# Spectrum combination in a hybrid block: its second half moved from GpSimd to VectorE, behind a later convolution

## Chip, cores and metric

One core of a Trainium2 chip runs the whole program. The metric is the device time of one execution in microseconds (us); lower is better. In the rows PE is TensorE, PEld its weight loads, DVE VectorE, ACT ScalarE, POOL GpSimd, SP SyncE; SPq and ACTq are the queues on which SP and ACT issue DMAs.

## What is computed

The reference is a two-layer block: a state-space model and a Hyena long convolution side by side in layer 0, windowed attention in layer 1, with a gated feed-forward in each. The change touches only the Hyena operator of layer 0:

```python
def long_conv(u, k):
    L = u.shape[1]
    uf = jnp.fft.rfft(u.astype(jnp.float32), n=2 * L, axis=1)
    kf = jnp.fft.rfft(k, n=2 * L, axis=0)
    return jnp.fft.irfft(uf * kf[None], n=2 * L, axis=1)[:, :L]

def hyena_op(hp, conv_w, conv_b, filt, bias):
    hp = conv_centred(hp, conv_w, conv_b)
    x0, x1, v = jnp.split(hp, 3, axis=-1)
    u = (x1 * v).astype(jnp.float32)
    k = hyena_filter(hp.shape[1], *filt)
    y = long_conv(u, k) + bias.astype(jnp.float32) * u
    return (x0.astype(jnp.float32) * y).astype(hp.dtype)
```

There are 1024 channels and 768 tokens (512 latent, 256 context). `uf * kf` is a complex product: four real products for each frequency, joined by an addition and a subtraction.

## The kernel before

**Engines and queues.** The program is written out engine by engine. Each engine works through its own list in order, and semaphores (`wait_ge`, `then_inc`) tie the lists together. There is no planner: the order of the Python calls is the order on the engine.

**Weights.** The matmuls run on numbers split in a high and a low part. A weight job is a 128 x 2048 tile in two halves b = 0 and 1, loaded by SP into one of three slots. For each half DVE makes the high part (`next_high`, then `split_high`, line 1606, tile weights_hi), POOL subtracts it to make the low part (`low`, line 2122, tile weights_lo), and PE then does 48 matmuls with it (`tiles`, lines 513, 514 and 518). PE can't start a half before its low part is there. Load n waits until PE has used the slot.

**Stage uv** (eight steps, n = 0 to 7) makes x1 and v, 128 channels a step. For each half, PE's block goes to PSUM, ACT copies it with the middle tap (line 1262), DVE adds the two side taps (`conv`, line 1707), and DVE casts the next weights (line 1606). Then POOL multiplies the two (`product`, line 2150) and PE transposes the result in the next step. In steps 4, 5 and 6 PE also transforms the first half of the channels to frequencies: one `spectrum` call (line 728, 8 matmuls, or 4 in step 6) behind the second block, then the modulation matmuls `ada` (line 580), then the second `spectrum` call, which waits for `u_sum`. That semaphore comes from DVE's `spectrum_sums` (lines 1716 and 1717). In step 7 there is no such call; six calls for the second half of the channels follow in one run.

**The spectrum step** is done six times (0 to 5: two halves of the channels by three groups of frequencies). DVE's `spectrum_products` (lines 1729 to 1733) writes the products into the buffer N4 and back into KS, the filter's spectrum. POOL's `spectrum_parts(n, True)` (lines 2160 to 2163) joins them in N4 by four instructions of 128 x 512 and signals `p_half`; `spectrum_parts(n, False)` (line 2168) makes the sum and the difference of N4 into KS by four more and signals `p_ready`. There is one N4, so `spectrum_products(n)` waits for `p_ready` n:

```python
if n:
    dve.wait_ge(p_ready, n)
...
pool.wait_ge(p_half, n + 1)
for odd, op in ((0, ALU.add), (1, ALU.subtract)):
    for at, k in enumerate((low_f, up)):
        ins = TT(KS[:, odd, k, cols], N4[:, at, :], N4[:, 2 + at, :], op)
ins.then_inc(p_ready, 1)
```

Steps 0 to 2 are begun by DVE at the end of uv steps 4 to 6, and done by POOL at the start of its uv steps 5 to 7. Steps 3 to 5 come after uv, on DVE: sums, products 3, sums, products 4, `x0_conv(0, 0)`, products 5, `x0_conv(0, 1)`.

**Stage x0** (four steps) is a projection like uv. `x0_conv(n, b)` is the convolution of block b and then `next_high`, the cast of the weights that PE wants in the next step. Between its blocks PE does the inverse transforms (`inverse(j)`, lines 781 and 782). `inverse(0)` waits for `p_ready` 3 and `inverse(4)` for `p_ready` 6; `inverse(j)` for larger j also waits for `gate(j - 1)` on DVE (line 1757), which stands behind `x0_conv`. ACT's z blocks wait for `p_ready` 6 as well.

Of the kernel before, what the change touches and what calls it, by code (L numbers as in the profile page):

```python
# [162 lines left out]
def build_kernel(nc, A, out):  # L163
    f32 = mybir.dt.float32
    f32r = mybir.dt.float32r
    ALU = mybir.AluOpType
# [3 lines left out]
    with ctx:  # L170
# [77 lines left out]
        KS = region(0, 2, 6, D)  # L248
# [1288 lines left out]
        def _(dve):  # L1537
# [154 lines left out]
            def next_high(gs, i, b):  # L1692

                if gs[-1] + 1 < len(JOBS):
                    dve.wait_ge(blocks_done, along([2 * g + 1 + b for g in gs], i))
                    split_high([SPLIT[NTH[g] + 1] for g in gs], i, b)
# [15 lines left out]
            def spectrum_sums(m, v, bank):  # L1712

                dve.wait_ge(u_even, m + 1)
                total, diff = (v[1], v[2]) if m % 2 else (v[0], v[3])
                TT(total, diff, PS[:, bank + 1, :], ALU.add)
                TT(diff, diff, PS[:, bank + 1, :], ALU.subtract).then_inc(u_sum, 1)

            def spectrum_products(n, v):

                c, f = divmod(n, 3)
                low_f, up = (f, f + 2) if f < 2 else (4, 5)
                cols = slice(512 * c, 512 * c + 512)
                dve.wait_ge(u_sum, 2 * n + 2)
                if n:
                    dve.wait_ge(p_ready, n)
                both = lambda x: x.unsqueeze(1).broadcast_to([P, 2, 512])
                k0, k1 = KS[:, :, low_f, cols], KS[:, :, up, cols]
                TT(N4[:, 0:2, :], both(v[0]), k0, ALU.mult)
                TT(N4[:, 3, :], v[2], KS[:, 0, up, cols], ALU.mult)  # L1730
                ch.link(TT(N4[:, 2, :], v[2], KS[:, 1, up, cols], ALU.mult))
                TT(k0, both(v[1]), k0, ALU.mult)
                TT(k1, both(v[3]), k1, ALU.mult).then_inc(u_prod, 1)

            for n in range(8):
                gs = [AT["uv"] + 3 * n]
                for b in range(2):
                    conv(gs, 0, b, "hcw", 24, lambda nm, o: dvec(nm, o + 8 + 8 * b, n), 2 * n + b + 1)
                    next_high(gs, 0, b)
                if 4 <= n < 7:  # L1740
                    for j in range(2):
                        spectrum_sums(2 * n - 8 + j, US[0], 4)
                    spectrum_products(n - 4, US[0])

            def x0_conv(n, b):
                g = AT["x0"] + 3 * n
                conv([g], 0, b, "hcw", 24, lambda nm, o: dvec(nm, o, 2 * n + b), 16 + 2 * n + b + 1, G[:, 2 * n + b, :])
                next_high([g], 0, b)
# [17 lines left out]
            dve.wait_ge(u_prod, 4)  # L1766
            for m in range(4, 6):
                spectrum_sums(6 + m, US[1], 2 * (m % 3))
            spectrum_products(4, US[0])
            x0_conv(0, 0)  # L1770
            spectrum_products(5, US[1])
            x0_conv(0, 1)
            for n in range(1, 4):
                x0_conv(n, 0)
                gate(2 * n - 2)
                x0_conv(n, 1)
                gate(2 * n - 1)
# [308 lines left out]
        def _(pool):  # L2086
# [63 lines left out]
                TT(T[:, 2, :], T[:, 0, :], T[:, 1, :], ALU.mult).then_inc(u_ready, 1)  # L2150
                low([AT["uv"] + 3 * (n + 1)], 0, (1,))

            def spectrum_parts(n, first):

                c, f = divmod(n, 3)
                low_f, up = (f, f + 2) if f < 2 else (4, 5)
                cols = slice(512 * c, 512 * c + 512)
                if first:
                    pool.wait_ge(u_prod, n + 1)
                    TT(N4[:, 0, :], N4[:, 0, :], KS[:, 1, low_f, cols], ALU.subtract)  # L2160
                    TT(N4[:, 1, :], N4[:, 1, :], KS[:, 0, low_f, cols], ALU.add)
                    TT(N4[:, 3, :], N4[:, 3, :], KS[:, 1, up, cols], ALU.subtract)
                    TT(N4[:, 2, :], N4[:, 2, :], KS[:, 0, up, cols], ALU.add).then_inc(p_half, 1)
                else:
                    pool.wait_ge(p_half, n + 1)
                    for odd, op in ((0, ALU.add), (1, ALU.subtract)):
                        for at, k in enumerate((low_f, up)):
                            ins = TT(KS[:, odd, k, cols], N4[:, at, :], N4[:, 2 + at, :], op)
                    ins.then_inc(p_ready, 1)

            for n in range(8):
                if n >= 5:
                    spectrum_parts(n - 5, True)
                    spectrum_parts(n - 5, False)
                product(n)


            x0 = AT["x0"]
            spectrum_parts(3, True)
            spectrum_parts(3, False)  # L2180
            low(following([x0]), 0, (0,))
            spectrum_parts(4, True)
            spectrum_parts(4, False)
            low(following([x0]), 0, (1,))
            spectrum_parts(5, True)
            low(following([x0 + 3]), 0, (0,))
            spectrum_parts(5, False)
            low(following([x0 + 3]), 0, (1,))
            for n in range(2, 4):
                low(following([x0 + 3 * n]), 0)  # L2190
            loops(pool, 4, lambda i: low(following([AT["z"] + 3 * n for n in range(4)]), i))
# [290 lines left out]
```

## Time and profile before

| what | value |
|---|---|
| three runs | 2264.3, 2269.23 and 2269.36 us, median 2269.23 |
| profiled execution | 2268.76 us |
| its span in the trace | 2266.9 us, so 1.9 us lie around it |
| mean granted TensorE clock | 0.964 |
| PE busy | 2113.8 us (93%) |
| DVE, POOL, ACT busy | 867.5, 820.2 and 439.3 us |

Busy time of PE is close to the span, so what moves the end is mostly where PE stands still. A row of the timeline gives the start of an instruction or of a run of like ones (x4), how long it took, and in brackets how long the engine had been idle and which instruction released it. A row of a windows view gives the busy time in a stretch and the mean granted clock: 1.00 is 2.4 GHz, 0.50 is 1.2 GHz.

### The profile page before, as it was taken

Reading aid. Unit: us, or ns where it says so; the run is one execution under the profiler, and the core shown is the slowest. Engines: PE = TensorE matmul, PEld = TensorE weight load, DVE = VectorE, ACT = ScalarE, POOL = GpSimd, SP = SyncE. Lnnn points to the kernel's source line nnn. Section 1 sums busy time; section 2 is a strip of 40 time slices with the busy share of each in tenths; the row PEclk is TensorE's granted clock in tenths of the full one; section 3 lists DMA queues with packets and bytes.
Section 4 is the critical chain, followed back from the end, with each engine's and each line's share of the span. In section 5 each row is a group of like instructions: output and inputs, shape, how many; then the busy total and the mean of one; then the engine's idle time right before and its main releaser. Section 6 shows DMA issues by size and latency. Waiting matters only on the chain.

```text
span 2266.9 us, 29807 instructions
## 1 busy us (share of the span) xinstructions
PE 2113.8 (93%) x11802; PEld 1683.6 (74%) x11802; DVE 867.5 (38%) x1249; ACT 439.3 (19%) x826; POOL 820.2 (36%) x442
## 2 busy tenths in 40 slices
PE   6989988999989978989999999998889989999997
PEld 2468656887877767878888888886666667888886
DVE  4543544202336764332221212233346663322334
ACT  2331110001344541031100010102016602100110
POOL 1443636112227755242222322224310134444442
PEclk9999988999989989999999999998989998999998
DMA  9534323333110011111111211111210021223222
GB/s 360 176 104 160 112 94 105 121 137 117 64 58 1 1 38 56 66 39 64 65 44 63 81 65 60 47 60 56 94 38 1 1 75 65 92 82 114 94 78 70
DMA packets 50838, 182.29 MB, mean 80 GB/s; under 512 B 5680, under 2 KB 5936, under 8 KB 49712
## 3 DMA queue, kind: packets, MB, share of 16 engines
q1 hardware_dynamic: 49296, 171.53, 22.4%
q10 hardware_dynamic: 928, 6.36, 0.8%
q0 software_dynamic: 512, 2.95, 0.4%
q8 instruction: 75, 1.23, 0.2%
q14 instruction: 27, 0.22, 0.0%
HBM read 178.72 MB, written 2.10 MB: 80 GB/s over the span
## 4 chain that ended last, share of the span: by engine, by line
PE 86%; DVE 6%; POOL 4%; ACT 2%; DMA 1%; issue 1%; ACTq 0%; DVEq 0%; SPq 0%
PE psum L513 21%; PE psum L518 21%; PE psum L514 21%; PE psum L1091 2%; PE psum L1079 2%; PE psum L1108 2%; PE psum L692 1%; POOL weights_lo L2122 1%; PE psum L728 1%; PE psum L580 1%; PE psum L907 1%; PE psum L655 1%; PE psum L932 1%; PE psum L542 1%; PE psum L536 1%
## 5 line engine op out<-in xcount | busy, mean ns | idle before, releaser
L2122 POOL TENSOR_TENSOR weights_lo<-weights,weights_hi 128x1024 fp32r<-128x1024 f32 (+1 forms) x232 | 514.8, 2220 | 1024.0 <-DVE weights_hi L1606 1024.0
L1606 DVE CAST weights_hi<-weights 128x1024 fp32r<-128x1024 f32 (+1 forms) x232 | 168.5, 728 | 890.0 <-PE psum L518 742.7
L518 PE MATMUL psum<-normed_lo,weights_hi 128*128 128x512 f32 x1760 | 508.7, 352 | 0.0
L513 PE MATMUL psum<-normed_hi,weights_hi 128*128 128x512 f32 x1088 | 392.5, 361 | 11.4 <-POOL weights_lo L2122 11.4
L514 PE MATMUL psum<-normed_hi,weights_lo 128*128 128x512 f32 x1088 | 374.6, 359 | 0.0
L518 PEld LDWEIGHTS psum<-normed_lo,weights_hi 128*128 128x128 f32 x1760 | 285.8, 190 | 16.7
L513 PEld LDWEIGHTS psum<-normed_hi,weights_hi 128*128 128x128 f32 x1088 | 205.2, 189 | 61.3 <-POOL weights_lo L2122 10.2
L513 PE MATMUL psum<-normed_first_hi,weights_hi 128*128 128x512 f32 (+1 forms) x672 | 234.4, 349 | 13.1 <-POOL weights_lo L2122 12.6
L514 PEld LDWEIGHTS psum<-normed_hi,weights_lo 128*128 128x128 f32 x1088 | 206.0, 189 | 35.0 <-issue 1.0
L514 PE MATMUL psum<-normed_first_hi,weights_lo 128*128 128x512 f32 (+1 forms) x672 | 214.6, 341 | 0.0
L513 PE MATMUL psum<-hidden_hi,weights_hi 128*128 128x512 f32 (+1 forms) x528 | 189.0, 358 | 0.0
L514 PE MATMUL psum<-hidden_hi,weights_lo 128*128 128x512 f32 (+1 forms) x528 | 178.8, 354 | 0.0
L513 PEld LDWEIGHTS psum<-normed_first_hi,weights_hi 128*128 128x128 f32 x672 | 128.8, 192 | 49.6 <-POOL weights_lo L2122 14.6
L518 PE MATMUL psum<-hidden_lo,weights_hi 128*128 128x512 f32 (+1 forms) x528 | 160.3, 358 | 0.0
L514 PEld LDWEIGHTS psum<-normed_first_hi,weights_lo 128*128 128x128 f32 x672 | 128.8, 192 | 16.6 <-issue 1.2
L513 PEld LDWEIGHTS psum<-hidden_hi,weights_hi 128*128 128x128 f32 x528 | 99.1, 188 | 23.5
L514 PEld LDWEIGHTS psum<-hidden_hi,weights_lo 128*128 128x128 f32 x528 | 99.3, 188 | 15.0
L1707 DVE SCALAR_TENSOR_TENSOR temps<-psum,vectors,temps 128x511 f32<-128x511 f32 x112 | 63.8, 612 | 100.6 <-ACT temps L1262 99.6
L1452 ACT ACTIVATE temps<-psum 128x768 f32<-128x768 f32 (+1 forms) x44 | 31.1, 708 | 360.4 <-PE psum L518 355.7
L1456 ACT ACTIVATE hidden_hi<-temps 128x768 f32 (+3 forms) x44 | 32.6, 740 | 334.1 <-DVE temps L1989 334.1
L518 PEld LDWEIGHTS psum<-hidden_lo,weights_hi 128*128 128x128 f32 x528 | 87.0, 188 | 9.0
L513 PE MATMUL psum<-mixed_hi,weights_hi 128*128 128x512 f32 x224 | 76.8, 343 | 8.5 <-POOL weights_lo L2122 8.5
(306 smaller groups left out, 2966.0 us busy)
## 6 DMA issues: line engine op xcount, KB each, us to landing
weights<-in_wall SPq DMA_DIRECT2D x264, 512.0 KB, 4.0
weights<-in_wall SPq DMA_DIRECT2D x32, 384.0 KB, 3.2
weights<-in_wall SPq DMA_DIRECT2D x32, 320.0 KB, 3.1
residual<-in_xT SPq DMA_DIRECT2D x1, 3072.0 KB, 16.0
residual<-in_xT ACTq DMA_DIRECT2D x1, 3072.0 KB, 10.9
phase<-in_tab ACTq DMA_DIRECT2D x2, 1280.0 KB, 5.6
out_T<-normed SPq DMA_DIRECT2D x2, 1024.0 KB, 4.3
normed<-in_window SPq DMA_DIRECT2D x1, 1536.0 KB, 8.8
```

Source lines behind the costliest of these rows:

```text
L513: mm(acc[:, lo:hi], WH[:, b, k, :], high[:, lo:hi], start=st, stop=False)
L514: mm(acc[:, lo:hi], WL[:, s, HALF * b + k, :], high[:, lo:hi], start=False, stop=False)
L518: ins = mm(acc[:, lo:hi], WH[:, b, k, :], low[:, lo:hi], start=False, stop=en)
L536: mm(accs[b][:, lo:hi], WH[:, b, k, :], high[:, lo:hi], start=k == 0, stop=False)
L1079: ins = mm(PSF[:, 1024 * e + at0:1024 * e + at1], QT[rows, 2 * g + j, b * P:b * P + P], KD[rows, g, key:key + at1 - at0], start=c in (0, 2 ...
L1091: ins = pe.transpose(PSF[:, 2048 + t * P:2048 + t * P + P], EX[:, n % 4, 1 + t * P:1 + t * P + P], C[:, IDENT, :])
L1108: ins = mm(PS[64 * e:64 * e + 64, 6, 0:256].rearrange("p (j c) -> p j c", j=2), VT[:, kt, 64 * g:64 * g + 64], heads_e, start=t == 0, stop ...
L1452: run(T[:, 0, lo:hi], pair(0)[:, lo:hi], ACT.Silu).then_inc(pair_free[0], 1)
L1456: run(at_row(HIDH, r)[:, lo:hi], T[:, 1, lo:hi], ACT.Copy).then_inc(hid_hi, 1)
L1606: dve.tensor_copy(WH[:, b, 0:n, :], W[:, s, HALF * b:HALF * b + n, :]).then_inc(w_hi, 1)
L1707: ins = STT(t[:, a:e], p[:, a + shift:e + shift], w, t[:, a:e], ALU.mult, ALU.add)
L2122: TT(WL[:, s, at, :], W[:, s, at, :], WH[:, b, 0:width(gs[0], b), :].bitcast(f32), ALU.subtract).then_inc(w_lo, 1)
```

## The change

The four instructions of `spectrum_parts(n, False)` leave POOL and become `spectrum_last(n)` on DVE, with the same operands and semaphores. In uv they stand at the end of DVE's steps 5, 6 and 7, behind both convolutions and casts and ahead of that step's `spectrum_sums`. After uv, `spectrum_last(3)` stands ahead of products 4, `spectrum_last(4)` behind `x0_conv(0, 0)` and ahead of products 5, and `spectrum_last(5)` behind `x0_conv(0, 1)`. POOL keeps the first half of each step in its old place, and its two low parts behind step 5 now follow one another.

```diff
--- before.py
+++ after.py
@@ -1732,11 +1732,24 @@
                 TT(k0, both(v[1]), k0, ALU.mult)
                 TT(k1, both(v[3]), k1, ALU.mult).then_inc(u_prod, 1)
 
+            def spectrum_last(n):
+
+                c, f = divmod(n, 3)
+                low_f, up = (f, f + 2) if f < 2 else (4, 5)
+                cols = slice(512 * c, 512 * c + 512)
+                dve.wait_ge(p_half, n + 1)
+                for odd, op in ((0, ALU.add), (1, ALU.subtract)):
+                    for at, k in enumerate((low_f, up)):
+                        ins = TT(KS[:, odd, k, cols], N4[:, at, :], N4[:, 2 + at, :], op)
+                ins.then_inc(p_ready, 1)
+
             for n in range(8):
                 gs = [AT["uv"] + 3 * n]
                 for b in range(2):
                     conv(gs, 0, b, "hcw", 24, lambda nm, o: dvec(nm, o + 8 + 8 * b, n), 2 * n + b + 1)
                     next_high(gs, 0, b)
+                if n > 4:
+                    spectrum_last(n - 5)
                 if 4 <= n < 7:
                     for j in range(2):
                         spectrum_sums(2 * n - 8 + j, US[0], 4)
@@ -1766,10 +1779,13 @@
             dve.wait_ge(u_prod, 4)
             for m in range(4, 6):
                 spectrum_sums(6 + m, US[1], 2 * (m % 3))
+            spectrum_last(3)
             spectrum_products(4, US[0])
             x0_conv(0, 0)
+            spectrum_last(4)
             spectrum_products(5, US[1])
             x0_conv(0, 1)
+            spectrum_last(5)
             for n in range(1, 4):
                 x0_conv(n, 0)
                 gate(2 * n - 2)
@@ -2150,42 +2166,30 @@
                 TT(T[:, 2, :], T[:, 0, :], T[:, 1, :], ALU.mult).then_inc(u_ready, 1)
                 low([AT["uv"] + 3 * (n + 1)], 0, (1,))
 
-            def spectrum_parts(n, first):
+            def spectrum_parts(n):
 
                 c, f = divmod(n, 3)
                 low_f, up = (f, f + 2) if f < 2 else (4, 5)
                 cols = slice(512 * c, 512 * c + 512)
-                if first:
-                    pool.wait_ge(u_prod, n + 1)
-                    TT(N4[:, 0, :], N4[:, 0, :], KS[:, 1, low_f, cols], ALU.subtract)
-                    TT(N4[:, 1, :], N4[:, 1, :], KS[:, 0, low_f, cols], ALU.add)
-                    TT(N4[:, 3, :], N4[:, 3, :], KS[:, 1, up, cols], ALU.subtract)
-                    TT(N4[:, 2, :], N4[:, 2, :], KS[:, 0, up, cols], ALU.add).then_inc(p_half, 1)
-                else:
-                    pool.wait_ge(p_half, n + 1)
-                    for odd, op in ((0, ALU.add), (1, ALU.subtract)):
-                        for at, k in enumerate((low_f, up)):
-                            ins = TT(KS[:, odd, k, cols], N4[:, at, :], N4[:, 2 + at, :], op)
-                    ins.then_inc(p_ready, 1)
+                pool.wait_ge(u_prod, n + 1)
+                TT(N4[:, 0, :], N4[:, 0, :], KS[:, 1, low_f, cols], ALU.subtract)
+                TT(N4[:, 1, :], N4[:, 1, :], KS[:, 0, low_f, cols], ALU.add)
+                TT(N4[:, 3, :], N4[:, 3, :], KS[:, 1, up, cols], ALU.subtract)
+                TT(N4[:, 2, :], N4[:, 2, :], KS[:, 0, up, cols], ALU.add).then_inc(p_half, 1)
 
             for n in range(8):
                 if n >= 5:
-                    spectrum_parts(n - 5, True)
-                    spectrum_parts(n - 5, False)
+                    spectrum_parts(n - 5)
                 product(n)
 
 
             x0 = AT["x0"]
-            spectrum_parts(3, True)
-            spectrum_parts(3, False)
+            spectrum_parts(3)
             low(following([x0]), 0, (0,))
-            spectrum_parts(4, True)
-            spectrum_parts(4, False)
+            spectrum_parts(4)
             low(following([x0]), 0, (1,))
-            spectrum_parts(5, True)
-            low(following([x0 + 3]), 0, (0,))
-            spectrum_parts(5, False)
-            low(following([x0 + 3]), 0, (1,))
+            spectrum_parts(5)
+            low(following([x0 + 3]), 0)
             for n in range(2, 4):
                 low(following([x0 + 3 * n]), 0)
             loops(pool, 4, lambda i: low(following([AT["z"] + 3 * n for n in range(4)]), i))
```

## Rows read from the trace of the kernel before

**Rows 1.** The page, chain that ended last, by engine.
```profile
PE 86%; DVE 6%; POOL 4%; ACT 2%; DMA 1%; issue 1%; ACTq 0%; DVEq 0%; SPq 0%
```

**Rows 2.** Waits from 230 to 420 us: who waited for whom, total us, times, longest.
```profile
PE psum L728 <- DVE phase L1717: 7.2, 3, 3.5
```

**Rows 3.** Timeline, uv stage n = 5: start, us, engine, line; in brackets idle before and releaser.
```profile
246.69 5.49 POOL L2168 TENSOR_TENSOR phase<-phase 128x512 f32<-128x512 f32 x4
...
255.64 1.82 POOL L2150 TENSOR_TENSOR temps<-temps 128x768 f32<-128x768 f32 x1 [1.16 <-issue]
...
256.00 2.02 DVE L1606 CAST weights_hi<-weights 128x1024 fp32r<-128x1024 f32 x1 [0.49 <-DMA weights<-in_wall]
...
257.94 0.67 DVE L1716 TENSOR_TENSOR phase<-phase,psum 128x512 f32<-128x512 f32 x1
...
258.10 2.35 POOL L2122 TENSOR_TENSOR weights_lo<-weights,weights_hi 128x1024 fp32r<-128x1024 f32 x1 [0.63 <-DVE weights_hi L1606]
...
259.27 3.70 PE L728 MATMUL psum<-phase 128*128 128x512 f32 x8 [1.85 <-DVE phase L1717]
```

**Rows 4.** Chain that ended last, stage x0: start us, us, what.
```profile
345.12 5.03 POOL phase L2168 x4
...
350.25 1.22 DVE phase L1729
...
352.07 0.61 DVE phase L1731
...
357.30 0.61 DVE weights_hi L1606
...
357.98 2.34 POOL weights_lo L2122
...
370.45 1.23 DVE phase L1729
...
378.18 2.35 POOL weights_lo L2122
...
391.51 1.85 PE psum L580 x16
```

**Rows 5.** Timeline, stage x0: PE's two blocks that waited, a convolution and a gate.
```profile
354.99 2.31 DVE L1707 SCALAR_TENSOR_TENSOR phase<-psum,vectors,phase 128x511 f32<-128x511 f32 x4
...
360.37 0.80 PE L513 MATMUL psum<-normed_first_hi,weights_hi 128*128 128x512 f32 x1 [4.24 <-POOL weights_lo L2122]
...
380.58 0.79 PE L513 MATMUL psum<-normed_first_hi,weights_hi 128*128 128x512 f32 x1 [5.06 <-POOL weights_lo L2122]
...
381.00 1.13 DVE L1757 SCALAR_TENSOR_TENSOR phase<-psum,filter_roots,phase 128x512 f32<-128x512 f32 x2
```

**Rows 6.** Timeline of POOL and DVE, two later stretches where both read SBUF.
```profile
822.38 5.74 POOL L2122 TENSOR_TENSOR weights_lo<-weights,weights_hi 128x1024 fp32r<-128x1024 f32 x2 [3.12 <-DVE weights_hi L1606]
...
822.82 6.98 DVE L1902 TENSOR_TENSOR phase<-phase 128x768 f32<-128x768 f32 x3
...
885.09 2.40 POOL L2122 TENSOR_TENSOR weights_lo<-weights,weights_hi 128x1024 fp32r<-128x1024 f32 x1 [5.94 <-DVE weights_hi L1606]
...
886.10 2.22 DVE L1582 TENSOR_TENSOR temps<-residual 128x768 f32<-128x768 f32 x1
...
888.35 0.96 DVE L1583 TENSOR_TENSOR temps<-temps 128x768 f32<-128x768 f32 x1
```

**Rows 7.** Stretches behind PE's waits: us, busy by engine, granted clock, DMA share, GB/s.
```profile
146.00:156.00 10.00, 9.96 (x48) 8.64 (x49) 1.90 (x1) 0.00 (x0) 4.15 (x2) 0.83 0.48 169
...
259.00:269.00 10.00, 9.73 (x44) 7.05 (x45) 5.51 (x8) 0.60 (x1) 1.44 (x1) 1.00 0.48 180
...
287.50:297.50 10.00, 9.98 (x35) 7.05 (x36) 5.46 (x7) 0.60 (x1) 1.20 (x1) 0.70 0.33 114
...
315.00:325.00 10.00, 8.84 (x20) 4.48 (x21) 1.95 (x3) 1.41 (x2) 2.46 (x2) 0.71 0.44 167
...
380.50:390.50 10.00, 9.92 (x43) 8.58 (x44) 1.63 (x3) 0.00 (x0) 10.00 (x8) 0.74 0.01 2
```

## The prediction

> **What bounds the kernel now.** I read the page first: PE holds 86% of the chain that ended last, DVE 6% and POOL 4% [rows 1]. So an edit on DVE and POOL counts only where PE stands still for it, and the question is which of PE's waits the change touches. I then listed PE's waits and laid the timelines of POOL, DVE and PE beside each other from 225 to 480 us, where the six spectrum steps lie. The reader is to see two places.
>
> In uv the steps 4, 5 and 6 end alike: PE has done `ada` and waits for DVE's sums, three times, 7.2 us in all [rows 2]. In step 5 the wait is 1.85 us. What is late is DVE: its cast began at 256.00, stood behind POOL's product until about 257.5 and ended at 258.0, and the sums came next in DVE's queue [rows 3]. DVE has no slack there. Whatever is put ahead of the sums delays PE by as much.
>
> In x0 the chain leaves PE for DVE and POOL twice over: POOL's second half, products, convolution, cast, POOL's low part, PE [rows 4]. PE waits 4.24 us for the low part ahead of its block at 360.37 and 5.06 us ahead of the one at 380.58 [rows 5]. There POOL's second half is wholly on the path.
>
> So the change takes work from POOL where that is on the path (spectrum steps 3 and 4), and puts work on DVE where DVE is on the path (spectrum steps 0 and 1, in uv steps 5 and 6).
>
> **What the second half costs on either engine.** On POOL four instructions take 5.03 us, and products start 5.13 us after the first began (345.12 to 350.25) [rows 4]. On DVE the nearest row is line 1731, the same shape with both inputs in SBUF: 0.61 us [rows 4]. Four make 2.44 us. The wait on `p_half` adds about nothing: a hand-over between DVE and POOL took 0.1 us (cast end 258.02 to POOL's 258.10) [rows 3]. The page "VectorE: DVE Perf Modes" of the Trainium skill (its section on the fixed extra latency of ops that read SBUF) gives (N + 151) / 0.96 ns for this operation, 691 ns at 512 elements, and says that the next one does not start until the pipe is empty; by it the four would be 2.76 us, and the whole sum an estimated 1.3 us worse than below. The trace has the 0.61 us that I use.
>
> **x0, spectrum step 3.** `spectrum_last(3)` starts at 345.1 and ends at 347.5, instead of 350.25: 2.7 us earlier. POOL has nothing else to do then. Products 4, the convolution, the cast and the low part follow as before, so PE's block begins at 357.7 and not at 360.37.
>
> **x0, spectrum step 4.** The first half stays on POOL behind that low part, four instructions at the price of the four above, 5.0 us. Then again 2.7 us are saved, and PE's second block begins at 380.58 - 5.4 = 375.2. PE's own work between the two blocks is shorter than the chain, so the gain is 5.4 us, no more: PE just waits there as before, some 5 us.
>
> **x0, spectrum step 5.** `spectrum_last(5)` now stands ahead of `x0_conv(1, 0)`, its cast and `gate(0)`. POOL ends its low part at 375.1, then the first half until 380.1; DVE's last to 382.6, convolution 2.3, cast 0.6 and gate 1.1 us [rows 4, 5] bring the gate to 386.6 and the next low part to 387.9. PE's block takes 10.9 us from 375.2 (380.58 to 391.51 before) and `ada` 1.85 [rows 4], so `inverse(1)` wants the gate at 388.0. It is hidden, with 1.4 us to spare. If that block ran throughout at 2.4 GHz, the cover would be gone and the gate 1.2 us late.
>
> **uv, spectrum steps 0 and 1.** `spectrum_last(0)` stands behind the cast that ends at 258.0, ahead of the sums. Its `p_half` has long come (POOL was at the second half from 246.69) [rows 3]. The four instructions cost 2.44 us if nothing disturbs them. But the same cast releases POOL's low part, 2.35 us from 258.10 [rows 3], and both sides read two tensors from SBUF. Two later rows show what then happens: POOL had begun at 885.09 and ran to 887.49, and DVE's addition of squares, begun at 886.10, took 2.22 us and ended at 888.32, 0.83 us after POOL, where the like instruction behind it took 0.96 us in all. At 822 three DVE instructions of that size took 6.98 us against two of POOL, so each stood behind one of POOL's [rows 6]. The engines take turns, instruction by instruction. Here one of the four will stand behind the low part: 2.44 + 2.35 less the 0.1 us of overlap, 4.7 us. The sums themselves read PSUM and SBUF and ran beside the low part at their usual pace. Bounds: 2.4 us for each step without the blocking, 4.8 us with it. I take 4.7, because the rows of blocking are the same POOL instruction. Two steps: 9.4 us lost. The page "SBUF — State Buffer" of the Trainium skill (section "Who interferes with whom") states it as a rule, and it is one against this change: a DVE instruction with two SBUF inputs and a GpSimd instruction that reads SBUF exclude each other for the whole of the one that was first. By it the loss is the 9.4 us, without it 4.9.
>
> **uv, spectrum step 2.** `spectrum_last(2)` in uv step 7 has no sums behind it for several us; DVE is idle there and the cover is enough. The same holds for the casts that POOL's second half now leaves alone: DVE waits for ACT afterwards. Nothing gained, nothing lost. No DMA is issued by the moved code; SP's loads are released by PE's blocks and move with them.
>
> **The clock.** Behind PE's waits of 3.5 us and more the granted clock is 0.50 for some us, behind the wait of 1.85 us it stayed at 1.00 [rows 3, 7]. The price of such a spell is the length of the stretch times what the clock lacks: 10 x 0.17 = 1.7, 3.0, 2.9 and 2.6 us [rows 7], mean 2.55. The wait in uv step 5 grows from 1.85 to 6.5 us, so a new spell comes: 2.55 us. The three old spells on the path (behind 284, 312 and 380) cost 8.5 us; they fall anew, and at the mean they would cost 7.65, 0.9 less. Net 1.7 us. Bounds: all four at 1.7, which makes -1.7, and all four at 3.0, which makes +3.5. The spell ahead of 370 goes, but what it delayed was waiting for the chain anyway: nothing.
>
> **The sum.** -5.4 (x0) + 9.4 (uv) + 1.7 (clock) = +5.7 us. On the profiled execution's 2268.76 us that is 2274.5. The median of the runs is 0.5 us higher, 2269.23, and 5.7 on it is 2274.9: my forecast, 0.25% slower. A measurement of this kernel tells about 0.3% (6.8 us) from no change, so this counts as no change.
>
> **Rivals.**
>
> *The clock takes its full price.* The same sum with 3.5 instead of 1.7 for the clock is +7.5 us, 2276.7. It decides for slower from 2.8 us on. For it speaks that the two spells nearest by in uv cost 3.0 and 2.9 us, against it the one of 1.7.
>
> *No blocking between DVE and POOL.* If `spectrum_last` gets through ahead of the low part, both steps in uv cost 2.4 each: -5.4 + 4.9 + 1.7 = +1.2 us, 2270.4. For it: DVE's first instruction is at the door at 257.94 and POOL's at 258.10 [rows 3]. Against it: in the rows nobody got two turns in a row while the other waited [rows 6].
>
> *The work in uv is hidden.* If PE's wait for the sums had another end than DVE's queue (the weights' landing, or PE's own work), `spectrum_last` would fit beside it: no loss, no new spell, -5.4 us, 2263.8. For it: the cast waited 0.49 us for its DMA. Against it: that DMA had landed before the cast began, and the sums start the moment the cast ends [rows 3].
>
> *The gain in x0 does not come*, because the gate of step 5 or a weight load is late: at most the 1.2 us above, which makes +6.9 us, 2276.1.
>
> **Chances.** My forecast 0.44; full clock price 0.24; no blocking 0.16; hidden 0.08; gate late 0.05; something else 0.03. Faster by over 0.3% would take the hidden case with cheap clock spells as well: 0.04. Slower by over 0.3% is the full clock price, the late gate and a little of the forecast's spread: 0.31. Within 0.3%: 0.65. The range begins at 2266, between the hidden case and the one without blocking. Its upper end takes all upper bounds together, 9.6 + 3.5 + 1.2 - 5.4 = 8.9 us, 2278.1, and half the 5 us by which the runs of before differ: 2281.
>
> **What the profile after would show.** In uv steps 5 and 6 the wait of line 728 for line 1717 is 6.5 and 8.2 us and not 1.85 and 3.5, with one `spectrum_last` instruction of about 2.9 us (blocked) among four, and the granted clock at 0.50 behind the first. In x0 PE's two waits for the low part are 1.5 and 5 us, products 4 start 2.5 us after the first half ends, and the clock stays at 1.00 behind the first wait. From 390 us on all that PE does is shifted by a constant. The prediction is wrong if DVE's four run unblocked, if the spells cost far from 2.6 us, or if a wait for the gate (line 781 for line 1757) appears.

## The result, and the profile after

The changed kernel took 2277.06 us (median of 7 runs, 2275.92 to 2278.96) against 2269.23 us for the kernel before (7 runs, 2264.3 to 2273.04). The ratio is 1.0033, 95% interval 1.0023 to 1.0044: 7.5 us slower, between 5 and 10. The forecast was 2274.9 us in a range of 2266 to 2281. A second set of runs gave 1.0038 (1.0024 to 1.0051).

The page of the changed kernel: PE's busy time is what it was, DVE has 24 instructions more and POOL 24 fewer, and the chain has moved by one per cent from POOL to DVE [rows 1].

```profile
PE 2115.8 (93%) x11802; PEld 1684.6 (74%) x11802; DVE 887.2 (39%) x1273; ACT 439.5 (19%) x826; POOL 790.1 (35%) x418
...
PE 86%; DVE 7%; POOL 3%; ACT 2%; DMA 1%; issue 1%; ACTq 0%; DVEq 0%; SPq 0%
```

Here are PE's waits from 230 to 420 us. The wait for the sums was 7.2 us in three pieces [rows 2]; now it is 16.3. That for POOL's low part was 4.24 and 5.06 us [rows 5] and is 6.4 in all.

```profile
PE psum L728 <- DVE phase L1717: 16.3, 3, 8.1
...
PE psum L513 <- POOL weights_lo L2138: 6.4, 2, 4.7
```

The timeline of uv step 5 (and the end of the wait in step 6) shows the new piece: DVE's four moved instructions (line 1743) stand where the sums stood [rows 3], and take 4.62 us. (Line numbers of the later kernels are shifted by the edits: POOL's low part, line 2122 before, is line 2138 here.)

```profile
258.67 1.82 POOL L2166 TENSOR_TENSOR temps<-temps 128x768 f32<-128x768 f32 x1 [5.45 <-issue]
...
259.04 2.00 DVE L1606 CAST weights_hi<-weights 128x1024 fp32r<-128x1024 f32 x1 [0.50 <-DMA weights<-in_wall]
...
260.96 4.62 DVE L1743 TENSOR_TENSOR phase<-phase 128x512 f32<-128x512 f32 x4
...
261.12 2.72 POOL L2138 TENSOR_TENSOR weights_lo<-weights,weights_hi 128x1024 fp32r<-128x1024 f32 x1 [0.63 <-DVE weights_hi L1606]
...
265.51 0.67 DVE L1716 TENSOR_TENSOR phase<-phase,psum 128x512 f32<-128x512 f32 x1
...
266.84 5.20 PE L728 MATMUL psum<-phase 128*128 128x512 f32 x8 [6.39 <-DVE phase L1717]
...
301.14 1.22 PE L728 MATMUL psum<-phase 128*128 128x512 f32 x1 [8.09 <-DVE phase L1717]
```

The view of line 1743 over the whole run tells how. Its columns are the least, the median and the longest duration in ns: of 24 instructions the median is 684, the longest 2827. One in each of the three groups of uv is that long. In step 5 it is the second of the four: it began at 261.56, while POOL's low part ran (261.12 to 263.84), and ended 0.54 us after it. The low part took 2.72 us where it took 2.35 before, which fits with its having stood behind the first of the four in turn. Undisturbed ones last 0.68 us and begin 0.60 us apart.

```profile
L1743 DVE TENSOR_TENSOR phase<-phase x24: 676/684/2827, 261.0 to 395.1; 128x512 f32<-128x512 f32 x24
```

In x0 the chain that ended last now runs through DVE's four, 2.51 us, where POOL's took 5.03 [rows 4]:

```profile
357.95 2.51 DVE phase L1743 x4
...
360.55 1.23 DVE phase L1729
...
367.61 0.61 DVE weights_hi L1606
...
368.29 2.35 POOL weights_lo L2138
...
375.67 2.51 DVE phase L1743 x4
...
378.27 1.23 DVE phase L1729
...
386.00 2.35 POOL weights_lo L2138
```

PE's two blocks there begin after waits of 1.66 and 4.72 us, against 4.24 and 5.06 [rows 5]:

```profile
370.69 0.50 PE L513 MATMUL psum<-normed_first_hi,weights_hi 128*128 128x512 f32 x1 [1.66 <-POOL weights_lo L2138]
...
388.40 0.80 PE L513 MATMUL psum<-normed_first_hi,weights_hi 128*128 128x512 f32 x1 [4.72 <-POOL weights_lo L2138]
```

These are the stretches behind PE's five waits of the changed kernel (the one at 327 us is the wait ahead of the last transposes, 3.51 us as before). The third number from the right is the granted clock. From 266.8 it is 0.85, where the same stretch of before had 1.00 (the one from 259 in [rows 7]); from 370.6, behind a wait that is now 1.66 us long, it is 1.00.

```profile
266.80:276.80 10.00, 9.96 (x37) 6.59 (x38) 4.03 (x6) 0.60 (x1) 0.00 (x0) 0.85 0.03 9
...
301.10:311.10 10.00, 9.96 (x42) 7.32 (x43) 5.82 (x7) 0.60 (x1) 0.00 (x0) 0.85 0.01 2
...
327.30:337.30 10.00, 8.96 (x18) 4.13 (x19) 5.85 (x7) 1.41 (x2) 2.72 (x1) 0.66 0.39 155
...
370.60:380.60 10.00, 9.91 (x55) 8.71 (x56) 4.82 (x7) 0.99 (x1) 5.04 (x5) 1.00 0.63 216
...
388.40:398.40 10.00, 10.00 (x46) 8.64 (x47) 5.05 (x9) 0.00 (x0) 4.88 (x4) 0.78 0.01 2
```

The same stretch of the kernel before, behind its wait of 4.24 us, had 0.74:

```profile
360.00:370.00 10.00, 9.63 (x43) 8.31 (x44) 0.00 (x0) 0.00 (x0) 9.92 (x9) 0.74 0.42 143
```

**Where the time went.** The same points on PE in both traces, in us:

| point | before | after | difference |
|---|---|---|---|
| second spectrum call, uv step 4 | 230.98 | 233.99 | +3.01 |
| end of the wait for the sums, step 5 | 259.27 | 266.84 | +7.57 |
| end of the wait for the sums, step 6 | 287.52 | 301.14 | +13.62 |
| last transposes, behind step 7 | 315.17 | 327.35 | +12.18 |
| x0, first block that waited | 360.37 | 370.69 | +10.32 |
| x0, second block that waited | 380.58 | 388.40 | +7.82 |
| `ada` in x0 step 2 | 418.92 | 426.44 | +7.52 |
| last wait of the run | 2252.49 | 2259.63 | +7.14 |

Of the 7.2 us by which the spans differ, 3.0 lie ahead of every edit. The part that the change touches is the distance from the first of these points to `ada` in x0 step 2. I call it D, as the expectations do: 187.9 us before, 192.5 after, 4.5 more. All the profiles below are compared by D and all the times by their ratio. D comes from one profiled execution of each kernel; the two of the changed kernel differ by 2.7 us, so a difference in D of less than that says little unless the waits show it too.

### The profile page after: what moved, and what is told of

Its sections match the earlier page's. It is cut to its first block, busy times and chain, and to the rows that moved or that the text cites. A ratio compares the mean times of both kernels' runs of the same rounds, so it can differ in the third digit from the quotient of the medians.

```text
span 2274.1 us, 29807 instructions
## 1 busy us (share of the span) xinstructions
PE 2115.8 (93%) x11802; PEld 1684.6 (74%) x11802; DVE 887.2 (39%) x1273; ACT 439.5 (19%) x826; POOL 790.1 (35%) x418
## 4 chain that ended last, share of the span: by engine, by line
PE 86%; DVE 7%; POOL 3%; ACT 2%; DMA 1%; issue 1%; ACTq 0%; DVEq 0%; SPq 0%
PE psum L513 21%; PE psum L518 21%; PE psum L514 21%; PE psum L1091 2%; PE psum L1079 2%; PE psum L1108 2%; POOL weights_lo L2138 1%; PE psum L692 1%; PE psum L728 1%; PE psum L580 1%; PE psum L655 1%; PE psum L907 1%; PE psum L932 1%; PE psum L536 1%; PE psum L542 1%
## 5 line engine op out<-in xcount | busy, mean ns | idle before, releaser
L513 PE MATMUL psum<-normed_hi,weights_hi 128*128 128x512 f32 x1088 | 391.2, 360 | 11.3 <-POOL weights_lo L2138 11.3
```

What stands on the lines that cost most here:

```text
L513: mm(acc[:, lo:hi], WH[:, b, k, :], high[:, lo:hi], start=st, stop=False)
```

## The experiments

Every time stands beside runs of the kernel before on the same chip. The versions with filled waits add matmuls of constants that nobody reads; the others hold the same instructions, in another order or on another engine.

| kernel | median us | ratio to before | D |
|---|---|---|---|
| before, five sets of runs | 2267.3 to 2269.2 | 1 | 187.9 |
| changed | 2277.06 | 1.0033 (1.0023 to 1.0044) | 192.5 |
| changed, again | 2277.97 | 1.0038 (1.0024 to 1.0051) | 195.1 |
| moves behind uv only | 2264.07 | 0.9984 (0.9974 to 0.9994) | 181.5 |
| moves in uv only | 2279.66 | 1.0054 (1.0041 to 1.0067) | 199.2 |
| moved between the sums | 2262.63 | 0.9981 (0.9973 to 0.9990) | 182.3 |
| POOL's low part waits | 2271.22 | 1.0013 (1.0004 to 1.0021) | 189.4 |
| waits filled, narrow | 2291.57 | 1.0097 (1.0082 to 1.0113) | 211.6 |
| waits filled, wide, too long | 2281.25 | 1.0056 (1.0042 to 1.0070) | 198.5 |
| waits filled, wide, fitted | 2272.24 | 1.0017 (1.0007 to 1.0027) | 189.1 |
| between the sums, first half of step 4 on DVE | 2258.64 | 0.9957 (0.9943 to 0.9971) | 176.6 |
| the same, two waits filled, too long | 2257.50 | 0.9955 (0.9942 to 0.9969) | 176.1 |
| the same, two waits filled, fitted | 2255.87 | 0.9944 (0.9926 to 0.9961) | 173.8 |

### The two halves of the change, each alone

Moves behind uv only: in uv POOL does the second halves as before.

```diff
-                if n > 4:
-                    spectrum_last(n - 5)
...
                 if n >= 5:
                     spectrum_parts(n - 5)
+                    spectrum_second(n - 5)
```

> Only the moves behind uv: the second halves of spectrum steps 3, 4 and 5 on DVE, those of steps 0, 1 and 2 on POOL as before. Theory (the loss is DVE's queue ahead of the sums in uv, the gain is POOL's second half on the path in x0): the distance D on PE from the second spectrum call of uv step 4 to ada of x0 step 2, 187.9 us before and 192.5 us after the change, becomes 187.9 - 5.1 = 182.8, give or take 1 us of clock; the time is 5 us below the kernel before, ratio 0.998. Rival (the whole effect is the clock's chance and both moves are worth little): D within 1.5 us of 187.9.

D is 181.5, 6.4 us less than before, and the time 3.6 us less (interval 1.4 to 5.9). PE's waits for the sums are those of before and the ones for the low part those of the changed kernel:

```profile
PE psum L728 <- DVE phase L1717: 7.2, 3, 3.5
...
PE psum L513 <- POOL weights_lo L2136: 6.4, 2, 4.7
```

Moves in uv only: `spectrum_last(3)` to `(5)` go and POOL does those second halves in their old places.

```diff
-            spectrum_last(3)
             spectrum_products(4, US[0])
             x0_conv(0, 0)
-            spectrum_last(4)
             spectrum_products(5, US[1])
             x0_conv(0, 1)
-            spectrum_last(5)
```

> Only the moves in uv: the second halves of spectrum steps 0, 1 and 2 on DVE, those of steps 3, 4 and 5 on POOL as before. Theory: PE waits 4.5 us longer in each of uv steps 5 and 6, so D is 187.9 + 9.1 + 0.8 (a clock spell more) = 197.8 us and the time is 9 to 12 us above the kernel before, ratio 1.004 to 1.005. Rival (the moves in uv are hidden and the loss came from elsewhere): D within 1.5 us of 187.9.

D is 199.2, 11.3 us more than before, and the time 12.2 us more (9.3 to 15.2). The waits are the other way round:

```profile
PE psum L728 <- DVE phase L1717: 16.3, 3, 8.1
...
PE psum L513 <- POOL weights_lo L2135: 10.2, 2, 5.9
```

The two add: -3.6 + 12.2 = +8.6 us in time and -6.4 + 11.3 = +4.9 us in D, against +7.5 and +4.5 (+7.2 in the second profile) of the whole change. Each D is 1.3 to 1.4 us from the value that I gave, which is within what the clock spells alone do from one execution to the next. The rival that both moves are worth little is out.

### The same instructions at another place in DVE's queue

```diff
-                if n > 4:
-                    spectrum_last(n - 5)
                 if 4 <= n < 7:
                     for j in range(2):
                         spectrum_sums(2 * n - 8 + j, US[0], 4)
+                        if n > 4 and j == 0:
+                            spectrum_last(n - 5)
```

> As the changed kernel, but in uv steps 5 and 6 the moved instructions stand between the two spectrum sums, where DVE waits about 4.4 us for ACT, and in step 7 at the end. Theory (what counts is the place in DVE's queue): PE's waits for the sums are 1.85 and 3.5 us again, no new clock spell, D is 182.8 us as with the moves behind uv alone, the time 5 us below the kernel before, ratio 0.998. Rival (the price is the work itself, or the quarrel over SBUF with POOL, wherever it stands): the second sums come late by 4.6 - 4.4 us or more in each step and D stays above 187.

D is 182.3 and the time 4.3 us below the kernel before: in both the same, within 1 us, as with the moves behind uv alone. The timeline of its step 5 shows PE starting at 260.37, right behind the first sums, while DVE's four run until 263.9. They took 3.66 us, for one again met POOL's low part, but the second sums had to wait for ACT until 264.73 anyway.

```profile
259.20 2.35 POOL L2140 TENSOR_TENSOR weights_lo<-weights,weights_hi 128x1024 fp32r<-128x1024 f32 x1 [0.63 <-DVE weights_hi L1606]
...
260.24 3.66 DVE L1743 TENSOR_TENSOR phase<-phase 128x512 f32<-128x512 f32 x4
...
260.37 3.70 PE L728 MATMUL psum<-phase 128*128 128x512 f32 x8 [1.84 <-DVE phase L1717]
...
264.73 0.69 DVE L1716 TENSOR_TENSOR phase<-phase,psum 128x512 f32<-128x512 f32 x1 [0.84 <-ACT phase L1288]
```

So neither the work nor the blocking cost PE anything at this place. The place ahead of the sums makes them cost.

### The blocking between DVE and POOL taken away

```diff
             def product(n):
...
                 TT(T[:, 2, :], T[:, 0, :], T[:, 1, :], ALU.mult).then_inc(u_ready, 1)
+                if n >= 5:
+                    pool.wait_ge(p_ready, n - 4)
                 low([AT["uv"] + 3 * (n + 1)], 0, (1,))
```

> As the changed kernel, but POOL's low part of the second weight half in uv steps 5, 6 and 7 waits until DVE has done the moved instructions, so the two do not read SBUF together. Theory (half of each 4.5 us is one instruction that stands behind POOL's low part): the four instructions take 2.5 us instead of 4.6, PE's waits in steps 5 and 6 are 4.3 and 6.0 us instead of 6.4 and 8.1, D is 192.5 - 4.2 = 188.3, and the time 3 to 4 us below the changed kernel. Rival (DVE's instructions are slow for another reason, such as the PSUM traffic or the DMAs): they stay at 4.6 us and D at 192.5.

The four take 2.48 us, no instruction of the 24 over 0.70, and the low part follows them:

```profile
260.00 2.48 DVE L1743 TENSOR_TENSOR phase<-phase 128x512 f32<-128x512 f32 x4
...
262.57 2.34 POOL L2138 TENSOR_TENSOR weights_lo<-weights,weights_hi 128x1024 fp32r<-128x1024 f32 x1 [3.04 <-DVE phase L1743]
...
263.74 2.93 PE L728 MATMUL psum<-phase 128*128 128x512 f32 x3 [4.25 <-DVE phase L1717]
```

```profile
L1743 DVE TENSOR_TENSOR phase<-phase x24: 676/682/695, 260.0 to 391.6; 128x512 f32<-128x512 f32 x24
```

PE's waits are 4.25 and 5.95 us and not 6.39 and 8.09; D is 189.4. By the ratios the time is 4.5 to 5.7 us below the changed kernel, of which the waits account for 4.3. So of the 4.5 us a step 2.1 were the blocking and 2.4 the instructions. The other cause that I had named for the slow ones is out: the edit leaves PSUM traffic and DMAs alone and only moves POOL's low part out of the way.

### The clock

> As the changed kernel, but PE fills its waits in uv steps 5 and 6 with 40 and 56 small matmuls (128 x 48) of constants into an unused corner of PSUM, behind ada and ahead of the wait for the sums. Nothing else changes and nobody reads them. Theory (part of the loss is the clock that falls in the longer waits): the granted clock stays at 1.00 behind both waits, the stretches behind them lose 1.5 us less each, and D is 192.5 - 2.9 = 189.6. Rival (the clock does not matter here, or small matmuls do not hold it): D stays at 192.5; if the small matmuls take over 0.11 us each they run past the sums and D grows.

The theory missed on both counts; what the last clause of the rival allowed for came. The 40 matmuls of 48 columns made 80 passes and ran from 259.21 to 271.9, far past the sums. And the clock fell under them. The windows view of that stretch shows PE busy throughout (5.00 of 5 us, 8.00 of 8), the clock at 1.00 and then at 0.52:

```profile
259.00:264.00 5.00, 5.00 (x47) 4.79 (x43) 5.00 (x5) 0.00 (x0) 3.05 (x2) 1.00 0.83 262
...
264.00:272.00 8.00, 8.00 (x40) 8.00 (x40) 1.63 (x3) 0.00 (x0) 0.00 (x0) 0.52 0.24 98
```

I then took wide ones, into the PSUM half that is free until the next block:

```diff
+            def fill_wait(g, count):
+                pe.wait_ge(pair_free[0], uses(0, g))
+                for _ in range(count):
+                    mm(PS[:, 0, :], C[:, IDENT, :], C[:, 0:4, :].rearrange("p a b -> p (a b)"), start=True, stop=True)
...
                 ada(gs[0] + 1)
+                if f:
+                    fill_wait(gs[0] + 3, 12 if f == 1 else 16)
                 if f is not None:
                     pe.wait_ge(u_sum, 2 * f + 1)
```

> As the changed kernel, but PE fills its waits in uv steps 5 and 6 with 12 and 16 wide matmuls (128 x 512 of constants into the PSUM half that is free until the next block, 0.43 us each at 2.4 GHz, 5.2 and 6.9 us against waits of 6.4 and 8.1 us). The narrow ones of the run before took 0.157 us for each of their 80 passes, ran 5 us past the sums and did not hold the clock. Theory (part of the change's loss is the clock): the clock stays at 1.00 behind both waits, and D, 192.5 and 195.1 us in the two profiles of the changed kernel, becomes 187.9 + 9.1 - 5.1 and less for the two spells that go, 189.0 to 190.5; the time is 3 to 5 us below the changed kernel, ratio to the kernel before 1.001 to 1.002. Rival (the clock spells behind these waits cost nothing on the path): D stays at 192 to 195.

D is 198.5: a miss in size again, as I had taken one pass for a whole matmul. Twelve made 24 passes, 10.6 us, and ended 4 us behind the sums. But the clock stayed at 1.00 behind them. With 6 and 8 in place of 12 and 16:

> As the changed kernel with PE's waits in uv steps 5 and 6 filled, with 6 and 8 wide matmuls instead of 12 and 16: one of them takes two passes of 0.43 us, so the run before ran 4 us and more past the sums in each step (D 198.5), while the clock did stay at 1.00. These fill 5.2 of 6.4 and 6.9 of 8.1 us. Theory (part of the change's loss is the clock): the sums set the end of both waits again, the clock stays at 1.00, and D, 192.5 and 195.1 us in the two profiles of the changed kernel, becomes 189.0 to 190.5; the time is 3 to 5 us below the changed kernel, ratio to the kernel before 1.001 to 1.002. Rival (the spells cost nothing on the path): D stays at 192 to 195.

D is 189.1 and the ratio 1.0017, as the theory had it. The fill ends at 265.97, PE waits 1.06 us for the same sums as ever, and both stretches behind the waits have the clock at 1.00:

```profile
260.55 5.42 PE L736 MATMUL psum<-consts 128*128 128x512 f32 x12
...
267.02 1.56 PE L728 MATMUL psum<-phase 128*128 128x512 f32 x3 [1.06 <-DVE phase L1725]
```

```profile
267.00:277.00 10.00, 9.98 (x45) 7.28 (x46) 5.54 (x7) 0.60 (x1) 0.00 (x0) 1.00 0.01 6
...
300.00:310.00 10.00, 10.00 (x52) 8.00 (x53) 6.08 (x7) 0.60 (x1) 1.27 (x2) 1.00 0.00 0
```

So with the sums as late as in the changed kernel, the low clock behind the two waits is 3.4 us of D against the first profile of the changed kernel, and 6.0 against the second. Not all of it is the change's: the kernel before has a spell behind its own wait of step 6 too, 3.0 us by [rows 7], and the fill takes that away as well. What the change itself adds by the clock is then 0.4 to 3.0 us. The ratios say 3.6 and 4.8 us for the fill, with intervals that overlap a little.

> The changed kernel unaltered, once more, beside the kernel before on this chip. Theory: ratio 1.002 to 1.004 again. In the first profile the changed kernel was already 3.0 us late at uv step 4, ahead of every edit, and 4.5 us were added between there and x0 step 2. If those 3.0 us are chance (where the clock's spells fell), the distance from the start to uv step 4 is another one here, between 228 and 236 us, while D is again 192.5, give or take 1 us. Rival (the change makes the front part longer): it is 234 again, against 231 for the kernel before.

The changed kernel once more: uv step 4 came at 231.9 us, not 234, and the kernel with the fitted fill, whose front part is the same, had it at 234.2. The 3.0 us ahead of the edits were chance. D was 195.1, outside what I gave (1 us about 192.5). PE's waits for the sums were the same (6.39 and 8.09 us); what differed was how long the clock stayed low behind them: its mean over the 10 us behind each was 0.70 and 0.78, against 0.85 and 0.85 in the first profile.

### A version that beats both

From the chain above: between PE's two blocks in x0, POOL's low part and first half follow each other (2.35 + 5.0 us) while DVE waits. The first half of step 4 goes to DVE as well, on top of the version with the moves between the sums.

```diff
+            def spectrum_first(n):
+                ...
+                dve.wait_ge(u_prod, n + 1)
+                TT(N4[:, 0, :], N4[:, 0, :], KS[:, 1, low_f, cols], ALU.subtract)
+                TT(N4[:, 1, :], N4[:, 1, :], KS[:, 0, low_f, cols], ALU.add)
+                TT(N4[:, 3, :], N4[:, 3, :], KS[:, 1, up, cols], ALU.subtract)
+                TT(N4[:, 2, :], N4[:, 2, :], KS[:, 0, up, cols], ALU.add).then_inc(p_half, 1)
...
             x0_conv(0, 0)
+            spectrum_first(4)
             spectrum_last(4)
```

> The arrangement with the moved instructions between the sums in uv, and the first half of spectrum step 4 on DVE as well, right ahead of its second half. Theory (in x0 the chain runs through POOL's low part and then its first half, 2.35 + 5.0 us, where DVE waits): DVE's eight instructions take 4.9 us and stand behind one low part once, 2.1 us, so the chain to PE's second block is 2.8 us shorter, and D is 182.8 - 2.8 = 180.0, perhaps 1 to 2 us less if PE's wait gets too short for the clock to fall; the time is 8 to 10 us below the kernel before, ratio 0.996. Rival (POOL and DVE block each other for most of the eight instructions): D stays at 182.8.

D is 176.6 and the time 9.8 us below the kernel before. One of the eight met the low part, 2.83 us for 0.68, and no more than one, as POOL had only one to do:

```profile
354.24 0.69 DVE L1752 TENSOR_TENSOR phase<-phase 128x512 f32<-128x512 f32 x1
...
354.40 2.72 POOL L2152 TENSOR_TENSOR weights_lo<-weights,weights_hi 128x1024 fp32r<-128x1024 f32 x1 [10.36 <-DVE weights_hi L1606]
...
354.84 2.83 DVE L1753 TENSOR_TENSOR phase<-phase 128x512 f32<-128x512 f32 x1
...
357.60 0.68 DVE L1754 TENSOR_TENSOR phase<-phase 128x512 f32<-128x512 f32 x1
```

D fell 3.4 us further than 180, and most of that is not the edit's. Point by point against the version that it builds on (D 182.3), 3.0 of the 5.7 us lie in uv, between the sums of step 6 and the last transposes, where both kernels hold the same code and PE's wait is 3.54 us in both. The clock stayed at 1.00 behind it here:

```profile
288.60:298.60 10.00, 9.96 (x51) 8.00 (x52) 9.56 (x11) 0.60 (x1) 1.51 (x2) 1.00 0.34 121
```

In the version that it builds on it was 0.69, in the kernel before 0.70 [rows 7]. The other 2.7 us come in x0 and are what the theory had (2.8): the wait ahead of the second block is gone (no wait for the low part but the first, of 2.1 us, is left), no low clock lies behind it, and one wait is new, 0.9 us of `inverse(1)` for the gate, the one that I had priced at 1.2. Then the same fill in the two waits of 3.5 us that all these kernels share, in uv step 6 and ahead of the last transposes:

> As the kernel with the sums first and the first half of step 4 on DVE (D 176.6), with 5 wide matmuls of constants in PE's wait of 3.5 us of uv step 6 and 6 in the one of 3.5 us ahead of the last transposes. Theory: both spells of 1.2 GHz behind these waits go, 2.5 to 3 us each, D is 171 to 172.5, the time 4 to 6 us lower, ratio to the kernel before about 0.994. Rival (the spells come later or elsewhere instead): D stays at 175 to 177.

D was 176.1, not 171 to 172.5: 5 and 6 matmuls were too many, for the reason above, and of the two spells that the fill was to remove, the one in uv step 6 was missing from the profile without a fill. With four in each:

> As the kernel with the sums first and the first half of step 4 on DVE, with 4 wide matmuls (3.4 us) in each of the two waits of 3.5 us instead of 5 and 6, which ran 0.8 and 1.6 us past them. Theory: both spells stay away as in the run before and the overrun goes, D is 173.5 to 174.5 us (176.1 and 176.6 in the two versions before), the time 2 to 3 us lower than theirs, ratio to the kernel before about 0.995. Rival (a wait filled nearly to its end lets the clock fall as an empty one): D stays at 176 to 177.

D is 173.8, the time 2255.87 us, 12.7 us below the kernel before. Point by point against the version without a fill (D 176.6), all 2.8 us lie between the last transposes and the first `ada` of x0, so they are the work of the second fill; that version had a clock of 0.66 over the 10 us there. By the ratios it is 3 us, within the two intervals, so this last gain is shown by the profiles and not by the times. The 0.9 us for the gate are there in both, and 1.5 us of the wait for the low part are back. The clock is 1.00 behind the two filled waits and behind the second block in x0:

```profile
289.50:299.50 10.00, 10.00 (x52) 8.03 (x52) 9.54 (x11) 0.60 (x1) 1.51 (x2) 1.00 0.38 128
...
312.00:322.00 10.00, 9.01 (x26) 4.17 (x25) 8.18 (x8) 1.41 (x2) 4.53 (x2) 1.00 0.60 215
...
369.70:379.70 10.00, 9.99 (x64) 7.74 (x64) 4.97 (x9) 0.99 (x1) 4.96 (x4) 1.00 0.02 7
```

## Why the prediction was right

**The place and the sign.** The step on which it hung, that whatever is put ahead of the sums delays PE by as much, held: the waits grew from 1.85 and 3.54 us to 6.39 and 8.09, by 4.54 and 4.55 (6.5 and 8.2 were predicted). The version that moves only the place showed it.

**The blocking.** 4.7 us a step was predicted, 4.62 is the length of the four; the wait grew by 4.5. Without POOL beside them they take 2.48 (2.44 predicted, from one row). One reading of the rows was off, without touching the sum: at 822 us not each of the three DVE instructions stood behind one of POOL's, but two (3.10 and 3.09 us); the third took 0.95. The rival "no blocking" is out, by the instruction of 2827 ns and by the version in which POOL waits. So is the rival "hidden", by the moves in uv alone.

**x0.** Predicted: -5.4 us at PE's second block, waits of 1.5 and 5 us. In the trace the difference fell from 12.91 us at the start of the first wait (356.12 and 369.03) to 7.82, which is 5.1 us; the waits are 1.66 and 4.72 us. The gate stayed hidden: it ended at 399.69 and `inverse(1)` began at 400.80, 1.1 us later, where I had given the cover 1.4. The spell at 370 did go, as predicted. The gain in x0 and the loss in uv (9.1 and not 9.4) are each 0.3 us smaller than predicted, so that the two together are +4.0 us in the forecast and in the trace alike: that they cancel is luck.

**The clock** is the term that stays open. I had priced the spells of before anew at their mean and got +1.7 us. In the first profile the terms are +1.50 (between the waits of steps 5 and 6), -1.44 and +0.73 (until x0) and -0.30 (behind the last wait of x0), together +0.5: 9.1 - 5.1 + 0.5 = +4.5. In the second they are 2.7 us more, +3.2. My value lies between the two, but no spell keeps to the mean of 2.55 us: priced the same way, the four spells of the first profile (behind 266, 301, 327 and 388) cost 1.5, 1.5, 3.4 and 2.2 us, 8.6 in all against 8.5 for the three of before, and those of the second (0.70, 0.78, 0.66 and 0.76) 11.0.

The time lies 2.2 us above the forecast, and why is not shown. The ratios put it 7.5 and 8.6 us above before; with +4.0 for uv and x0 that would leave 3.5 to 4.6 us for the clock, more than either profile has. But the predicted 5.7 us lie within both intervals (5.2 to 10.0 and 5.4 to 11.6 us). The rival "the clock takes its full price" (2276.7 us) is the nearest to the measured 2277.06; it shares all terms with the forecast but this one, and the runs don't tell the two apart.

**One sentence was wrong.** From 390 us on the shift was to be constant. It was 7.51 us from 399 to 546 us, then 9.04 us, and 7.14 at the end. The step at 554 us is a spell that the kernel before did not have there, 10 x 0.17 = 1.7 us:

```profile
554.00:564.00 10.00, 9.96 (x52) 8.81 (x53) 7.14 (x18) 2.23 (x4) 0.00 (x0) 0.83 0.00 0
```

**The size.** I had said that 6.8 us is about what can be told from no change and forecast 5.7. The measured 7.5 lies just beyond, in the case to which I gave 0.31 and not in that of 0.65: "counts as no change" did not hold. The interval reaches from 5 to 10 us, so it lies clear of zero, on the side that was forecast.

## What to carry to other kernels

When work moves to a faster engine, find the instruction of that engine for which the bound engine waits, and put the work behind it: here the same 24 instructions made the kernel 0.33% slower ahead of the sums and, in uv between the first sums and the second, 0.19% faster. Look at what the other engine does just then, too. A semaphore that releases both at once makes them meet, and the one that is late pays for the other's instruction. A wait on the bound engine has two prices, its length and the clock behind it, and the second differs from one execution to the next. Where the wait can't be removed, wide matmuls that end before it does kept the clock up: in the changed kernel two fills gave 3.4 us of D back against its first profile and 6.0 against its second (3.6 and 4.8 us by the ratios), in the best version one gave 2.8 us of D.

## What the runs showed of the hardware that I had not expected

PE was busy all the time with matmuls of 48 columns, and 5 us after their start the granted clock fell from 1.00 to 0.52 on the mean of the next 8 us, that is to 1.2 GHz. With 512 columns in the same wait it stayed at 1.00, for 10.4 us in the longer fill. So the clock fell here without a pause of PE. The two fills differ in more than the columns (in the constants, and in weight loads, which took 8.00 of the 8 us with 48 columns), and no run separates these.

A pause didn't always bring a low clock either: behind the wait of 3.54 us in uv step 6, with the same code around it, the mean over 10 us was 0.70, 0.73 and 0.69 in three kernels (before, moves behind uv only, moved between the sums) and 1.00 in a fourth (first half of step 4 on DVE).

A plain fp32 matmul of 128 x 512 shows as two records of 0.43 us each at 2.4 GHz: six of them made the x12 above, 5.42 us with the weight loads. So the x8 of line 728 are four matmuls, where I had written eight, and that is why the fills of 12 and 16 and of 5 and 6 ran past their waits.

The same front part on the same inputs reaches uv step 4 between 231.0 and 234.2 us, and the medians of the kernel before in five sets of runs were 2267.3 to 2269.2 us. A profile of one execution can't tell 3 us; the distance between two points near the edit can, but for the clock spells between them.
